# First head by token tile, paced additions and a shared one-hot fill in a streaming encoder layer

### What does this kernel compute?

```python
def _peer_block(x, ln_g, w_q, sub_keys, peer_u, peer_v):
    h = _rms(x, ln_g)
    q = (h @ w_q).reshape(b, s_len, PEER_HEADS, 2, PEER_QUERY_DIM // 2)
    sc = jnp.einsum('bshpd,hpkd->bshpk', q, sub_keys)
    s_top, i_top = lax.top_k(sc, PEER_TOPK)
    cand = s_top[..., 0, :, None] + s_top[..., 1, None, :]
    cidx = i_top[..., 0, :, None] * PEER_NKEYS + i_top[..., 1, None, :]
    ...
    s_fin, pos = lax.top_k(cand, PEER_TOPK)
    e_idx = jnp.take_along_axis(cidx, pos, axis=-1)
    gate = jax.nn.softmax(s_fin, axis=-1)
    ...
        act = jnp.einsum('tkd,td->tk', peer_u[ii], hh)
        w = gg * jax.nn.gelu(act)
        return jnp.einsum('tk,tkd->td', w, peer_v[ii])
    ...
    return x + out
```

### What does the change do?

Three things change, with the constants that place them.

First, for head 0 (the two query columns `n` = 0 and 1 of the first block) TensorE runs the four weight chunks for token tile 0, then for tile 1, with 128-column matmuls instead of 256-column ones; after the first chunk of tile 1 it makes the scores of tile 0 (`scores_first`), whose queries ScalarE has copied by halves. VectorE routes head 0 alone, takes four dot products, and then routes head 1. The routing pieces move four to eight slots later, and the dot products on TensorE begin at slot 30 instead of 26 (31 slots instead of 33).

Second, for the last eight one-hot groups ScalarE fills the second-key half (`fill_second`) and VectorE only the first-key half.

Third, an addition of a gathered half row follows each of these groups but the last, so that 8 are done there instead of 4 (`V_FIRST`); the next four additions (n = 9 to 12) wait until GpSimd has issued the gather that the addition before them released (`vg_begun`). The last eight additions are sorted so that token tile 0 ends first.

```diff
 GT = 4
 NWG = P // GT
 NHOT = 2
-ON_PE = list(range(26, SLOTS - 5, 3))
+HALVED = 2 * NWG - 8
+ON_PE = list(range(30, SLOTS - 5, 3))
 DIAG_LAG = 6
 QT = 32
 PARTS1 = ((0, 64, 0), (64, 32, 64), (96, 32, 96))
...
     if q < NWG:
         return SLOTS + 17 + 15 * (q // 4) // 2
     if q < NWG + 16:
-        return SLOTS + 82 + (q - NWG) * 11 // 8
-    return SLOTS + 112 + (q - NWG - 16) * 7 // 4
+        return SLOTS + 82 + (q - NWG) * 3 // 2
+    return SLOTS + 113 + (q - NWG - 16) * 15 // 8
 
 
 def hots_before(q, act):
 
     return sum(on_act(i) == act for i in range(q))
 
-PIECES = {n: p for p, n in enumerate([8, 12, 16, 20, 26, 31, 36, 41, 46] + [51 + 11 * i // 2 for i in range(12)])}
-GATES_AT = {50: 0, 114: 1}
-V_FIRST = 4
+
+def hots_made(q):
+
+    return (GT + 1) * hots_before(min(q, HALVED), False) + GT * max(q - HALVED, 0)
+
+PIECES = {n: p for p, n in enumerate([12, 16, 20, 24, 30, 35, 40, 45, 50] + [56 + 21 * i // 4 for i in range(12)])}
+GATES_AT = {54: 0, 114: 1}
+SECOND_HEAD_AT = 4
+V_FIRST = 8
+V_PACED = 18
 V_TILE = [0] * V_FIRST
 for _ in range(TT * SLOTS - V_FIRST):
     V_TILE.append(int((V_TILE.count(1) + 1) * (SLOTS - V_FIRST) <= (V_TILE.count(0) + 1 - V_FIRST) * SLOTS))
+V_TILE[-8:] = sorted(V_TILE[-8:])
 V_SLOT = [V_TILE[:n].count(t) for n, t in enumerate(V_TILE)]
 
 
...
         mlog, mmax, mexp, mprobs, mpT_done, mpT_ready, mo_done, moT_ready = (sem(n) for n in
             ("mlog", "mmax", "mexp", "mprobs", "mpT_done", "mpT_ready", "mo_done", "moT_ready"))
         moT_hi = sem("moT_hi")
-        pq_first = sem("pq_first")
+        pq_first, pq_early, scores_early = sem("pq_first"), sem("pq_early"), sem("scores_early")
         pq_done, pq_stored, scores_done, scores_read = (sem(n) for n in
             ("pq_done", "pq_stored", "scores_done", "scores_read"))
         sfin_ready, gexp, gate_ready, routed = (sem(n) for n in ("sfin_ready", "gexp", "gate_ready", "routed"))
...
                     pool.wait_ge(dotted, direct(last + 1))
                 c = V_TILE[n] * SLOTS + V_SLOT[n]
                 gather(vgath[n % NVG], v_halves, half_idx[:, c:c + 1], vg_ready[n % NVG])
+                if NVG <= n < V_PACED:
+                    pool.sem_inc(vg_begun, 1)
 
 
         @block.scalar
...
 
             def store_queries(cc):
 
+                if cc == 0:
+                    for t, done in enumerate((pq_early, pq_stored)):
+                        act.wait_ge(pq_first, t + 1)
+                        for q in range(2):
+                            c = q * SEQ + t * P
+                            nc.scalar.activation(qTp[q][:, t * P:(t + 1) * P], ps[:, 2 * t, c:c + P], ACT.Copy).then_inc(done, 1)
                 for q in range(4 * cc, 4 * cc + 4):
-                    if q == 0:
-                        act.wait_ge(pq_first, 1)
+                    if q < 2:
+                        continue
                     elif q % 4 == 0 or q == 2:
                         act.wait_ge(pq_done, cc + 1)
                     b = 2 * (cc % 2) + q % 4 // 2
...
             store_wT(0)
             make_rows(1)
 
+            def fill_second(q):
+
+                half, g = hot[q % NHOT][:, 1], q % NWG
+                act.wait_ge(spread, q - NHOT + 1)
+                act.wait_ge(keysT_stored, 2)
+                for k in range(GT):
+                    st.mark(nc.scalar.activation(half[:, k, :], iota[:, :], ACT.Abs, scale=-1.0,
+                                                 bias=keysT_of[1][:, 1, g * GT + k:g * GT + k + 1]))
+                st.settle()
+                nc.scalar.activation(half.rearrange("p t n -> p (t n)"), half.rearrange("p t n -> p (t n)"),
+                                     ACT.Relu, bias=1.0, scale=-1.0).then_inc(second_ready, 1)
+
             def work_groups(a, b):
 
                 for q in range(a, b + 1):
                     if q < b and on_act(q):
                         fill_hot(q)
+                    elif HALVED <= q < b:
+                        fill_second(q)
                     if q > a:
                         store_wide((q - 1) // NWG, (q - 1) % NWG)
 
...
 
                 for k in range(NG):
                     n = g * NG + k
+                    if n == SECOND_HEAD_AT:
+                        route_alone(1)
                     if n in PIECES:
                         route_piece(PIECES[n])
                     if n in GATES_AT:
...
                 dve.wait_ge(wT_stored, 1 if t == 0 else 2 + (g >= 16) + (g >= 24))
                 if q >= NHOT:
                     dve.wait_ge(spread, q - NHOT + 1)
-                V.tensor_tensor(hot[q % NHOT][:, 1], keysT_of[t][:, 1, g * GT:(g + 1) * GT].unsqueeze(2).to_broadcast([P, GT, P]),
-                                iota[:, :].unsqueeze(1).to_broadcast([P, GT, P]), ALU.is_equal).then_inc(hot_ready, 1)
+                if q < HALVED:
+                    V.tensor_tensor(hot[q % NHOT][:, 1], keysT_of[t][:, 1, g * GT:(g + 1) * GT].unsqueeze(2).to_broadcast([P, GT, P]),
+                                    iota[:, :].unsqueeze(1).to_broadcast([P, GT, P]), ALU.is_equal).then_inc(hot_ready, 1)
                 for k in range(GT):
                     n = g * GT + k
                     V.tensor_scalar(hot[q % NHOT][:, 0, k, :], iota[:, :], keysT_of[t][:, 0, n:n + 1], wT_of[t][:, n:n + 1],
                                     ALU.is_equal, ALU.mult).then_inc(hot_ready, 1)
 
-            for h in range(2):
-                dve.wait_ge(scores_done, h + 1)
+            def route_alone(h):
+                dve.wait_ge(scores_done, h + 1) if h else dve.wait_ge(scores_early, 1)
                 pick_keys(0, h, [ps[:, M + h, q * NKEY:(q + 1) * NKEY] for q in range(2)])
                 pick_pairs(0, h, 1)
                 name_experts(0, h, 1)
+
+            route_alone(0)
             for g in range(GROUPS):
                 dots(g, 0)
             dve.wait_ge(gate_ready, 2)
...
                     dots(g, 1)
                     weigh(1, 0)
                     continue
-                if g == GROUPS + 13:
+                if g == GROUPS + 14:
                     weigh(1, 1)
                 dots(g, 1)
 
...
 
                 t = V_TILE[n]
                 dve.wait_ge(vg_ready[n % NVG], 16 * (n // NVG + 1))
+                if V_FIRST < n <= V_PACED - NVG:
+                    dve.wait_ge(vg_begun, n)
                 if V_SLOT[n]:
                     dve.wait_ge(vgathered, max(m for m in range(n) if V_TILE[m] == t) + 1)
                 V.scalar_tensor_tensor(xa[:, t, 0:HALF], vgath[n % NVG], (acts1 if t else acts)[:, V_SLOT[n]:V_SLOT[n] + 1], xa[:, t, 0:HALF],
...
             add_gathered(0)
             for q in range(2 * NWG - QT // GT, 2 * NWG):
                 make_hot(q)
-                if q % 2 and q < 2 * NWG - 1:
-                    add_gathered((q - 2 * NWG + QT // GT) // 2 + 1)
+                if q < 2 * NWG - 1:
+                    add_gathered(q - HALVED + 1)
             dve.wait_ge(weighted, 4)
             for n in range(V_FIRST, TT * SLOTS):
                 if n == DENSE_ADDS:
...
             pe.wait_ge(evacuated[0], 2 * 21)
             pe.wait_ge(evacuated[1], 2 * 20)
 
+            def scores_first(q):
+                pe.wait_ge(pq_early, q + 1)
+                ins = T.matmul(ps[:, M, q * NKEY:(q + 1) * NKEY], qTp[q][:, 0:P], keysT[:, q, :], start=True, stop=True)
+                if q:
+                    ins.then_inc(scores_early, 1)
+
             def scores(q):
                 h, half = q // 2, q % 2
                 pe.wait_ge(pq_stored, q + 1)
                 if half == 0 and h >= 2:
                     pe.wait_ge(scores_read, h // 2 * 2)
                     pe.wait_ge(scores1_stored, h - 1)
-                for t in range(TT):
+                for t in range(h == 0, TT):
                     b = half * NKEY
                     ins = T.matmul(ps[:, M + 2 * t + h % 2, b:b + NKEY], qTp[q][:, t * P:(t + 1) * P], keysT[:, q, :], start=True, stop=True)
                 if half:
...
                 if cc >= 2:
                     pe.wait_ge(pq_stored, 4 * (cc - 1))
 
-                for ns in ((0, 1), (2, 3)) if cc == 0 else (range(4),):
+                if cc == 0:
+                    for t in range(TT):
+                        for j in range(NRING):
+                            weights, loaded, value = pq_place(j)
+                            if t == 0:
+                                pe.wait_ge(loaded, value)
+                                pe.wait_ge(rowsT_act, NU + 2 * j + 2)
+                                pe.wait_ge(rowsT_dve, NU + 2 * j + 2)
+                            elif j == 1:
+                                scores_first(0)
+                                scores_first(1)
+                            for n in range(2):
+                                for k in range(KPC):
+                                    c = n * SEQ + t * P
+                                    ins = T.matmul(ps[:, 2 * t, c:c + P], weights[:, k, n * P:(n + 1) * P],
```

(22 more changed lines are left out.)

### Where does the old version spend its time?

How to read it: one execution, slowest core, us unless ns; L and a number is a source line. 1 busy time by engine, 2 the same in 40 slices (tenths; PEclk the granted TensorE clock), 3 DMA queues, 4 the chain that set the end, 5 groups by cost and what they waited for, 6 DMA issues and landing times.

```text
span 2085.8 us, 20507 instructions
## 1 busy us (share of the span) xinstructions
PE 1722.3 (83%) x7529; PEld 1392.6 (67%) x7529; DVE 1484.9 (71%) x2041; ACT 746.2 (36%) x1332; POOL 733.5 (35%) x528
## 2 busy tenths in 40 slices
PE   7999999999999998998888853343427999999990
PEld 6888777888888886887877742332425666666660
DVE  5555544554566655489999999999997666666668
ACT  5443545555554545200332227884631000000000
POOL 0000000000000000055667688867675544544445
PEclk9999999999999999999999975555558999999995
DMA  7554544655565554399999999999997999999999
GB/s 255 183 190 173 182 142 151 225 178 197 187 224 199 182 193 153 110 402 408 401 411 416 421 421 421 422 414 421 368 394 287 409 409 409 409 409 409 409 398 343
DMA packets 183635, 643.24 MB, mean 308 GB/s; under 512 B 21090, under 2 KB 21746, under 8 KB 149874
## 3 DMA queue, kind: packets, MB, share of 16 engines
q0 software_dynamic: 74944, 408.45, 48.5%
q1 hardware_dynamic: 108418, 233.42, 31.3%
q10 hardware_dynamic: 176, 0.07, 0.0%
HBM read 639.80 MB, written 2.10 MB: 308 GB/s over the span
## 4 chain that ended last, share of the span: by engine, by line
PE 43%; DVE 22%; DMA 21%; ACT 5%; POOL 5%; issue 4%; DVEq 0%; ACTq 0%; POOLq 0%
PE ps L1435 35%; DMA late<-in_peer_v,rope 19%; DVE late L1309 11%; POOL late L442 5%; PE ps L1656 3%; DVE resid L1392 3%; DMA late<-in_peer_u,mask 2%; ACT att L854 1%; DVE stage L1359 1%; PE ps L1695 1%; PE ps L1470 1%; ACT stage L854 1%; ACT normed L810 1%; PE ps L1459 1%; ACT att L861 1%
## 5 line engine op out<-in xcount | busy, mean ns | idle before, releaser
L1435 PE MATMUL ps<-weight_parts,rowsT_parts 128*128 128x512 f32 x3264 | 753.3, 391 | 1.4 <-DVE rowsT_parts L1172 1.4
L1435 PEld LDWEIGHTS ps<-weight_parts,rowsT_parts 128*128 128x128 f32 x3264 | 609.3, 188 | 128.4 <-DVE rowsT_parts L1172 1.8
L910 DVE TENSOR_TENSOR weight_parts<-weight_ring,weight_parts 128x1024 fp32r<-128x1024 f32 x272 | 331.1, 1225 | 326.7 <-ACT weight_parts L490 325.6
L1742 PE MATMUL ps<-normed,late 128*128 128x512 f32 x1024 | 439.8, 592 | 0.7 <-ACT late L829 0.7
L490 ACT ACTIVATE weight_parts<-weight_ring 128x1024 fp32r<-128x1024 f32 x272 | 286.9, 1060 | 361.4 <-PE ps L1435 360.9
L1742 PEld LDWEIGHTS ps<-normed,late 128*128 128x128 f32 x1024 | 302.3, 295 | 137.8 <-ACT late L829 1.0
L1309 DVE CUSTOM_DVE_ANT_0 late<-late,normed 128x2048 f32<-128x2048 f32 x159 | 357.7, 2290 | 6.9 <-DMA late<-in_peer_u,expert_idx 2.9
L442 POOL DMA_INDIRECT late<-in_peer_v,rope x256 | 264.1, 1031 | 253.7 <-DVE resid L1392 235.3
L442 POOL DMA_INDIRECT late<-in_peer_u,expert_idx x128 | 211.7, 1654 | 229.5 <-DVEq L1249 105.7
L442 POOL DMA_INDIRECT late<-in_peer_u,mask x128 | 250.3, 1955 | 82.5 <-DVE tri L1309 49.0
L1392 DVE SCALAR_TENSOR_TENSOR resid<-late,head_v,resid 128x1024 f32<-128x1024 f32 x128 | 164.4, 1285 | 90.9 <-DMA late<-in_peer_v,rope 90.6
(11 more groups left out here) (240 smaller groups left out, 1255.9 us busy)
## 6 DMA issues: line engine op xcount, KB each, us to landing
weight_ring<-in_w_in SPq DMA_DIRECT2D x88, 1024.0 KB, 4.9
normed<-in_peer_v SPq DMA_DIRECT2D x128, 512.0 KB, 6.8
weight_ring<-in_w_out SPq DMA_DIRECT2D x16, 1024.0 KB, 5.0
weight_ring<-in_w_peer_q SPq DMA_DIRECT2D x13, 1024.0 KB, 5.1
weight_ring<-in_w_mkv SPq DMA_DIRECT2D x8, 1024.0 KB, 4.9
weight_ring<-in_w_fox_up SPq DMA_DIRECT2D x8, 1024.0 KB, 5.0
weight_ring<-in_w_ret_up SPq DMA_DIRECT2D x8, 1024.0 KB, 5.0
weight_ring<-in_w_mq SPq DMA_DIRECT2D x4, 1024.0 KB, 5.2
```

The source lines that it names most:

```text
L910: V.tensor_tensor(ws[:, 1, n % NRING], raw[:, n // 2 % NRING, n % 2 * KU:(n % 2 + 1) * KU], ws_hi[:, n % NRING], ALU.subtract).then_inc(lo ...
L1435: ins = T.matmul(ps[:, 2 * par + t, :], hTs[:, rp, k0 + KU * i + kk, t * P:(t + 1) * P], ws[:, wp, n % NRING, kk, :], start=i == 0 and kk ...
L1742: ins = T.matmul(ps[:, 2 * t + b, :], wide0[:, i // 64, :, i % 64] if t == 0 else wide1[:, :, i], vdense[i % NVD][:, b * CW:(b + 1) * CW], ...
```

### How long did it take before?

| what | value |
|---|---|
| median of 3 runs | 2093.24 us (2090.57 to 2094.1) |
| the profiled execution's own time | 2087.95 us |
| span of its profile | 2085.8 us |
| TensorE (PE) busy | 1722.3 us, 83% |
| VectorE (DVE) busy | 1484.9 us, 71% |
| ScalarE (ACT) busy | 746.2 us, 36% |
| GpSimd (POOL) busy | 733.5 us, 35% |
| HBM read | 639.80 MB, 308 GB/s over the span |

### What was predicted before the run?

DMA and VectorE were taken to bound the first gather phase, DMA the second. An earlier start (6 us) and the transition (5 us) summed to -11 us, giving 2082.5 us, range 2075 to 2090.5.

### Did it help?

New time over old: 0.9964, so close to no change.

The changed kernel took 2083.43 us (median of 5 runs, 2082.16 to 2087.36) beside 2094.1 us for the kernel before on the same chip (2090.57 to 2095.25). The ratio is 0.9964, with a 95% interval of 0.9949 to 0.9979: some 7.5 us less, between 4.4 and 10.7. The two medians lie 10.7 us apart, the upper end of that interval; from here on kernels are compared by such ratios with their intervals.

A forecast was written before the change was run, and what follows sets the result against it.

The forecast's parts named there:

- an earlier start of the gather stream: Head 0's start: first routing and gather about 8 us earlier, some 4 us given back; first phase ends 6 us earlier.
- the transition between the two gather phases: The 42 us stretch between gather phases, DMA share 0.72, 12 us lost: four more additions there recover 5 us.
- four half rows at 1.29 us each: Transition: four more additions let four more half rows of 0.52 MB load at 407 GB/s, 5 us.
- The step that the groups would end some 2 us later: Transition: ScalarE's half takes 2.5 us beside VectorE's 2.3, so one-hot groups may end 2 us later, hidden by DMA.
- The first half of this step: Ahead of the first scores: 80 128-column matmuls at 0.11 us take 8.9 us, so first gather begins about 8 us earlier.
- The rival, that loading weights into TensorE would set their pace: Head 0's 128-column passes at weight-load pace: start gains nothing, dots and groups cost 5 to 8 us, 2099 us; slower 0.05.
- The step that failed: Start of the gather stream: whatever starts it earlier should reach the end; first phase ends 4 to 8 us earlier.
- Two dot products moved to VectorE: First gather phase: two dot products leave TensorE, 2 x 2.29 us less two diagonal reads, some 4 us given back.

### Why the total was right and two of its terms were not

The time fell from 2094.1 to 2083.43 us on one chip, a ratio of 0.9964 (0.9949 to 0.9979), where 2082.5 us had been predicted from 2093.24. The sum was 6 us from an earlier start of the gather stream and 5 us from the transition between the two gather phases (first the rows of `peer_u`, then the half rows of `peer_v`). The direction and the total came out, but the terms did not: the new front (head 0 finished by token tile, with the routing moved to later slots) brought nothing that the runs resolve, and the transition about twice its 5 us. That the sum came out was luck: the two errors have opposite signs and nearly cancel.

**The main cause is the transition.** With the transition's part alone put into the kernel before (ScalarE fills half of the last eight one-hot groups, an addition behind each but the last, paced additions, sorted end) the kernel took 2081.62 us beside 2093.55, a ratio of 0.9945 (0.9930 to 0.9959). The new front alone, with the old transition, took 2094.58 us beside 2093.55, a ratio of 1.0005 (0.9992 to 1.0017). In the profile of the transition alone 509.9 us pass from the last dot product to the end, 518.9 in the kernel before. In the 60 us behind the last dot product the DMA engines move 361 GB/s instead of 306; 55 GB/s for 60 us are 3.3 MB, and at the 409 GB/s of the stretch behind, where their share is 1.03, that is 8.1 us of loading done earlier.

**Why the transition was worth more than 5 us.** The prediction counted four half rows at 1.29 us each. The pacing (VectorE's next additions wait until GpSimd has issued the gather that the addition before released) had no term in its sum. In the kernel before, one gather issue of GpSimd lasts 6.52 us while VectorE runs six additions back to back behind the last one-hot group; the six buffers empty, and VectorE then waits 6.74 us for a row. With the pacing alone taken out of the changed kernel the issue of 6.52 us is back, the DMA engines move 136 GB/s for 12 us, 517.0 us pass to the end instead of 509.1, and the kernel took 2086.85 us beside 2090.71 (ratio 0.9983). The Trainium skill's page "SBUF — State Buffer", section "Who interferes with whom", says that a VectorE instruction with two inputs in SBUF contends with a GpSimd instruction that reads SBUF and that one of the two then waits. The addition has two such inputs and the gather reads its row numbers from SBUF; a long issue beneath additions agrees with the page, and that it lasts until behind the last of six is what the two traces show.

**ScalarE's half was needed as well.** With whole groups left on VectorE and all else as changed, the dense product started 27.0 us behind the last dot product instead of 23.2, and 516.0 us passed to the end. So the end part takes 516.0 us with more additions and pacing but without ScalarE's half, 517.0 us with more additions and ScalarE's half but without pacing, and 509.1 us with all three; with the old transition it took 518.9 us in the kernel before and 521.9 us beside the new front. Neither of the two partial kernels fills the gap. How much each gains by itself, 2 to 6 us, is not resolved, as the two kernels with the old transition differ by 3 us themselves. The kernel with whole groups on VectorE took 2089.06 us beside 2093.55, a ratio of 0.9978 (0.9969 to 0.9988), whose interval meets that of the changed kernel, so that its size rests on the trace. The step that the groups would end some 2 us later because of ScalarE, hidden by the DMA, was right in kind: in the changed kernel the dense product started 0.9 us later behind the last dot product (23.2 us instead of 22.3).

**Sorting the last additions brought little.** From the dense additions to the end the profiles before and after take 40.9 and 40.7 us; no run has the sorting alone.

**Why the early start brought so little.** The first half of this step was right: 128-column matmuls ran at 0.11 us, the 80 ahead of the first scores took 8.93 us where 8.9 had been predicted, and the first gather was issued 8.8 us earlier. The rival, that loading weights into TensorE would set their pace, did not occur. The step that failed is that the stream would start earlier by that much. The DMA engines were two thirds busy then: in the kernel before the query weights were being loaded from 878.88 us on, 10 us ahead of its first gather, at a DMA share of 0.66 to 0.67, which leaves some 3.4 us. In the changed kernel the first row landed 9.4 us behind its issue and the next ones 3.2 us apart; the median from issue to landing rose from 10.6 to 16.9 us for gathers and from 17.4 to 22.2 us for the weight loads. The fifth dot product, behind which the routing of head 1 no longer differs, came 49.1 us behind the start of the query projection instead of 50.9 (46.8 to 49.2 in the five kernels that have the new front). So 2 to 4 us were left of 8.8. What the DMA engines moved fits that: in the 41 us from the first of these weight loads on, 388 GB/s instead of 363, which is 1.0 MB, or 2.5 us at the 407 GB/s of the second phase; and these loads began 0.9 us later (18.4 us behind the start of the query projection instead of 17.5). The Trainium skill's page "DMA: Bandwidth & Descriptors", section "Queues, rings and completion order", says that a DMA engine takes turns between the queues that it has work for; that both kinds of transfer became slower agrees with it.

**What was not foreseen: a wait of 7.9 us.** The change moved the first gate shift, with which VectorE prepares the gate's exponential on ScalarE, from slot 50 to slot 54 (the routing pieces moved by two to five slots, not by four to eight). Until then ScalarE stands idle before the exponential, for 18.07 us, and its copies of the row of slot 48 come behind it; the diagonal of that row, which TensorE makes from those copies and VectorE reads, is wanted at slot 54 too. TensorE waited 15.22 us for ScalarE, and VectorE 7.9 us for TensorE. With the shift alone put back to slot 50 the kernel took 2078.45 us beside 2093.55, a ratio of 0.9929 (0.9914 to 0.9945), and the longest such wait shrank to 1.0 us. The DMA engines did not hide the wait, as they ran dry with it: GpSimd's next gather waited 14.35 us for TensorE, and the DMA share fell to 0.04 for 4 us and to 0.66 for another 4.5, where it stayed at 0.99 to 1.01 with the shift at slot 50.

**What was given back.** Two dot products moved to VectorE were priced at some 4 us. No run undid them alone. The sum of the traces fits: with the gate shift at slot 50 the fifth dot product is 4.1 us earlier than in the kernel before and the last one 0.8 us earlier, so 3.3 us were given back between them. What the front is worth without the long wait is small: with the gate shift at slot 50 the ratio is 0.9929 where the transition alone has 0.9945, some 3 us, and the two intervals overlap.

**What stays open.** How much of the 2 to 4 us a different order of weight loads and gathers would return was not tried, nor the pacing with only four additions.

### What carries over to other kernels?

A gather that can be issued earlier is worth what the DMA engines had free in that time, so look at what they moved then, not at when the first gather was issued. When work is shifted by some slots, list for each engine what stands behind each of its waits in its program: here a gate shift four slots later put a copy behind the very point at which its result was wanted, made VectorE wait 7.9 us, and moved the ratio from 0.9929 to 0.9964. At a change of phase count the rows in flight and the pace of their issue together: more additions, a relieved VectorE and paced issues brought the part behind the last dot product from 518.9 to 509.1 us, and more additions with only one of the other two left it at 516.0 and 517.0.

### What did the runs show of the hardware?

A gather issue of GpSimd took 0.94 to 1.14 us where VectorE's additions were spaced and 6.52 us when VectorE's additions of 1.28 us, with two inputs in SBUF, followed one another without a gap; it ended 0.8 us behind the last of them in the kernel before (1594.26 and 1593.45 us). With the pacing taken out of the changed kernel it was the same (1598.64 and 1597.82 us). So the issue ended behind the whole row of additions and not behind one of them. Waits of VectorE for GpSimd's issue, four in number, removed that, and the issues then took 1.98 and 1.13 us.

Gathers and weight loads that ran at the same time both landed later: gathers issued 8.8 us earlier took 16.9 us from issue to landing instead of 10.6 (median), the weight loads beside them 22.2 instead of 17.4.
